# Order of the last value unit, the heads' values and the output units at the end of an mLSTM layer

### What is the reference?

```python
proj = h @ w_in                      # q, k, v, output gate o, gates
sc = einsum('bhtd,bhsd->bhts', q_, k_) * dmat
num = inter * (q_ @ c_st) + einsum('bhts,bhse->bhte', sc, v_)
out = num / maximum(abs(den), exp(-m_t))
...
hs = hs * rsqrt(mean(hs * hs, axis=-1) + EPS)     # per head
hs = hs.reshape(bsz, s, A_V) * head_g
hs = hs * sigmoid(o)
return hs @ w_out
```

### What does the change do?

On TensorE the values of heads 0 to 2 move inside the last value unit, behind the scores of heads 4 and 5; heads 6 and 7 move behind the second output unit. The turns of the groups stand before output unit 0, after unit 1 and after unit 3. ScalarE and VectorE follow: the first group's squares and root stand before `keep_v(1, ...)`, the first group's mean, gate and scale before the scores of heads 6 and 7, and the split of output unit 4 ahead of the second group's rounding.

```diff
 # ScalarE
                 split_hi(ub + M_OUT + 2)
+                head_squares(0)
+                head_sqrt(0)
                 for tt in range(TT):
                     keep_v(1, tt)
-                head_squares(0)
-                head_sqrt(0)
+                og_round(0)
+                split_hi(ub + M_OUT + 3)
                 head_squares(1)
                 head_sqrt(1)
-                og_round(0)
-                split_hi(ub + M_OUT + 3)
+                split_hi(ub + M_OUT + 4)
+                og_round(1)
                 head_squares(2)
                 head_sqrt(2)
-                og_round(1)
-                for u in range(M_OUT + 1, M_UNITS - 1):
+                for u in range(M_OUT + 2, M_UNITS - 1):
+                    if u == M_OUT + 4:
+                        og_round(2)
                     split_hi(ub + u + 3)
-                    if u == M_OUT + 2:
-                        og_round(2)
 # VectorE
                 split_lo(ub + M_OUT + 2)
-                for h in range(4, HEADS):
-                    scores(h)
+                scores(4)
+                scores(5)
                 head_mean(0)
                 head_gate(0)
                 head_scale(0)
+                scores(6)
+                scores(7)
+                og_rest(0)
+                split_lo(ub + M_OUT + 3)
                 head_mean(1)
                 head_gate(1)
                 head_scale(1)
-                og_rest(0)
-                split_lo(ub + M_OUT + 3)
+                split_lo(ub + M_OUT + 4)
+                og_rest(1)
                 head_mean(2)
                 head_gate(2)
                 head_scale(2)
-                og_rest(1)
-                for u in range(M_OUT + 1, M_UNITS - 1):
+                for u in range(M_OUT + 2, M_UNITS - 1):
+                    if u == M_OUT + 4:
+                        og_rest(2)
                     split_lo(ub + u + 3)
-                    if u == M_OUT + 2:
-                        og_rest(2)
 # TensorE
-                v_unit(ub + M_V1[3], 3, lambda: score_pair(4))
+                def early_heads():
+                    score_pair(4)
+                    for h in range(3):
+                        head_values(h)
+
+                v_unit(ub + M_V1[3], 3, early_heads)
                 score_pair(6)
-                for h in range(4):
-                    head_values(h)
+                head_values(3)
+                og_turn(0)
                 pe.wait_ge(v_kept, 2 * TT)
-                for h in range(4, HEADS - 1):
-                    head_values(h)
-                og_turn(0)
-                head_values(HEADS - 1)
+                head_values(4)
+                head_values(5)
                 for k in range(KT - 2):
                     pe.wait_ge(og_lo, k + 1)
                     out_unit(ub + M_OUT + k, k, XS)
-                    if k == 0:
+                    if k == 1:
+                        head_values(6)
+                        head_values(7)
                         og_turn(1)
-                    if k == 2:
+                    if k == 3:
                         og_turn(2)
```

### What did one profiled run look like?

The page is one execution under the profiler, slowest core; times in us unless marked ns, Lnnn a source line. Parts: engine busy times, 40 slices in busy tenths (PEclk is TensorE's granted clock), DMA queues, the critical chain, the costliest instruction groups (busy, mean ns, idle before and its releaser), DMA issues.

```text
span 846.3 us, 9658 instructions; the slowest of 8 cores (843.2 to 846.3 us)
## 1 busy us (share of the span) xinstructions
PE 802.7 (95%) x3623; PEld 646.8 (76%) x3623; DVE 554.2 (65%) x694; ACT 467.6 (55%) x659; POOL 4.2 (0%) x20
## 2 busy tenths in 40 slices
PE   5999999999999999979999998999899998879995
PEld 4888888888888888868988886888688887656662
DVE  4575444444443222248795578999889998688886
ACT  5452222222223222334549368888798888777865
POOL 0000000000000000000000001000000000000000
PEclk9999999999999999999999999999999999989998
DMA  7523233323334233342647978999999999999992
GB/s 205 174 76 102 97 100 100 100 99 100 100 87 118 88 96 110 100 141 85 206 168 206 286 233 258 323 336 321 336 319 335 320 330 316 335 321 333 330 318 72
DMA packets 50799, 170.95 MB, mean 202 GB/s; under 512 B 5432, under 2 KB 8760, under 8 KB 50752
## 3 DMA queue, kind: packets, MB, share of 16 engines
q1 hardware_dynamic: 50752, 170.33, 63.1%
HBM read 170.05 MB, written 0.26 MB: 201 GB/s over the span
## 4 chain that ended last, share of the span: by engine, by line
PE 86%; DVE 6%; ACT 3%; DMA 3%; issue 1%; SPq 0%; DVEq 0%; ACTq 0%
PE ps L1661 77%; PE ps L1667 3%; DMA deep_x_lo<-stream 2%; DVE w_lo L1138 2%; PE ps L1962 2%; ACT w_hi L709 1%; PE ps L1774 1%; PE ps L1980 1%; DVE xt L1470 1%; DMA consts<-consts_in 1%; PE ps L1788 1%; DVE tail_lo L1138 1%; DVE xs_lo L1510 0%; DVE fold L1532 0%; ACT b_p L1060 0%
## 5 line engine op out<-in xcount | busy, mean ns | idle before, releaser
L1138 DVE TENSOR_TENSOR w_lo<-raw,w_hi 128x1024 fp32r<-128x1024 f32 (+1 forms) x113 | 133.7, 1203 | 82.7 <-ACT w_hi L709 81.7
L1661 PE MATMUL ps<-x_hi,w_hi 128*128 128x512 f32 (+1 forms) x416 | 160.4, 386 | 12.4 <-DVE x_lo L1165 12.3
L1661 PE MATMUL ps<-x_hi,w_lo 128*128 128x512 f32 (+1 forms) x416 | 159.7, 384 | 0.0
L1661 PE MATMUL ps<-x_lo,w_hi 128*128 128x512 f32 (+1 forms) x416 | 159.5, 383 | 0.0
L709 ACT ACTIVATE w_hi<-raw 128x1024 fp32r<-128x1024 f32 (+1 forms) x113 | 114.8, 1041 | 77.8 <-PE ps L1661 73.0
L1661 PEld LDWEIGHTS ps<-x_hi,w_hi 128*128 128x128 f32 x416 | 79.1, 190 | 28.1 <-issue 12.9
L1661 PEld LDWEIGHTS ps<-x_lo,w_hi 128*128 128x128 f32 x416 | 79.2, 190 | 15.4
L1661 PEld LDWEIGHTS ps<-x_hi,w_lo 128*128 128x128 f32 x416 | 79.2, 191 | 15.2
L1661 PE MATMUL ps<-w_hi,xs_hi 128*128 128x512 f32 (+1 forms) x180 | 72.9, 405 | 4.1 <-DVE xs_lo L1510 2.3
L1661 PE MATMUL ps<-w_hi,xs_lo 128*128 128x512 f32 (+1 forms) x180 | 70.4, 391 | 0.0
L1219 DVE TENSOR_TENSOR tb<-ps,rs 128x512 f32<-128x512 f32 x22 | 15.2, 689 | 84.2 <-PE ps L1661 84.2
(11 more groups left out here) (277 smaller groups left out, 1438.4 us busy)
## 6 DMA issues: line engine op xcount, KB each, us to landing
raw<-stream SPq DMA_DIRECT2D x69, 512.0 KB, 8.4
deep_mix<-stream SPq DMA_DIRECT2D x54, 512.0 KB, 18.5
raw<-gate_up SPq DMA_DIRECT2D x41, 512.0 KB, 4.2
deep_x<-stream SPq DMA_DIRECT2D x36, 512.0 KB, 18.5
deep_x_hi<-stream SPq DMA_DIRECT2D x36, 512.0 KB, 18.5
deep_x_lo<-stream SPq DMA_DIRECT2D x36, 512.0 KB, 18.6
spare<-stream SPq DMA_DIRECT2D x18, 512.0 KB, 18.5
raw<-down SPq DMA_DIRECT2D x16, 512.0 KB, 3.7
```

The costliest lines, as they stand in the source:

```text
L1138: dve.tensor_tensor(lo[:, at, cols], src[:, cols], hi[:, at, cols].bitcast(F32), ALU.subtract).then_inc(lo_split, 1)
L1661: ins = pe.matmul(dst, lhs, rhs, start=start and n == 0, stop=stop and n == 2)
```

### How long did it take before?

| | us |
|---|---|
| median of 3 runs | 851.31 |
| lowest, highest | 849.32, 920.18 |
| profiled execution, its own time | 848.14 |
| span of its slowest core (core 7) | 846.3 |
| TensorE busy in it | 802.7 (95%) |
| VectorE, ScalarE busy in it | 554.2 (65%), 467.6 (55%) |

### What was predicted before the run?

TensorE was taken to bound the kernel, with waits of 1.15 and 0.60 us. The first goes, the second grows, so the last pair starts 0.3 to 0.4 us later than 506.56: 851.5 us forecast, range 848.4 to 854.

### What happened to the run time?

Change in run time: +0.34%.

The changed kernel takes 852.95 us (median of 20 runs) against 850.19 us before: 1.0034 times as long, with a 95% interval of 1.0023 to 1.0045. That is some 2.8 us more, small but clear of the noise, and inside the forecast range (848.4 to 854). Three of the 20 runs of either kernel, in which the cores of a die ran at a lower clock and the time was 3% or more longer, are left out of the ratio.

A forecast was written before the change was run, and what follows sets the result against it.

The forecast's parts named there:

- The first wait goes: TensorE's 1.15 us idle before output unit 0, for the first head's low part, should vanish; unit 0 starts near 493.8, not 496.87.
- The short wait forecast before the first turn: On TensorE, the first group's turn was to come with about 0.3 us of wait for the scores of head 7.
- The wait before the last pair of output units grows through the chain on ScalarE and VectorE: TensorE's 0.60 us wait there grows to 1.5: third root near 501.5, VectorE's last low split done at 506.8, against 506.41.
- the 1.75 us of both old waits: TensorE's waits of 1.15 us before output unit 0 and 0.60 before the last pair: all that a reordering can give back.
- nothing else on the way to the last pair changes: Unwritten in the sum: only engine chains set the last pair's start, 0.3 to 0.4 us later than 506.56; no late weights.
- one microsecond here is one at the end: With DMA engines and TensorE fully busy afterwards, this stage's gain or loss reaches the end about one for one, no more.

### Why was the prediction right in its total and wrong in its account?

The main cause of the measured 2.8 us: the weights (512 KB) of the last output unit land late, because the change holds back the six 512 KB loads that are requested ahead of them for the next feed-forward, and TensorE's wait for them is followed by a lower clock. They landed 8.9 to 12.2 us after their issue on the eight cores, against 3.5 to 4.9 before. With that unit requested third in line instead of seventh, and all else as the change has it, they landed after 3.1 to 5.1 us and the kernel took 849.89 us, 1.0001 times the kernel before. With those six loads alone held back in the kernel before, it took 851.76 us, 1.0019 times (1.0003 to 1.0034). With only the values of heads 0 to 2 moved inside the last value unit of the kernel before, it took 851.48 us, 1.0011 times (0.9997 to 1.0026), with longer waits in the trace but no difference that the time shows for certain.

*The first wait goes: right.* The prediction had the 1.15 us wait before the first output unit vanish and that unit start at 493.8 us. No such wait is left on any core, and the unit starts at 493.73 on core 7. The short wait forecast before the first turn is not in the list either; a similar one of 0.41 us stands before the third.

*The wait before the last pair of output units grows through the chain on ScalarE and VectorE: right in kind, a little large in size.* The root of the third group of heads was forecast at 501.5 us and came at 501.35; VectorE's low split of the last unit's weights was to end at 506.8, and with the last unit's weights requested early the last pair started at 506.73, against 506.56 before (core 7 in each case). TensorE then waited 1.16 to 1.19 us on every core, for 1.5 forecast. So the removed and the new wait nearly cancel, and the ratio of 1.0001 is the reordering's own worth. Whether no order could give back more than the 1.75 us of both old waits, as the prediction said, no run here tests.

*That nothing else on the way to the last pair changes: wrong.* This is the step that failed, and it was not written as a term at all: the sum ran through the engines' chains and took every weight unit as landed. Putting three heads' values (2.7 us from their first matmul to the next unit's) inside the last value unit moved the end of that unit, and with it the release of the buffers behind it. The loads for the next feed-forward went out at 489.19 instead of 486.48 us, the DMA engines stood at a share of 0.09 from 486 to 490 and at 0.99 from 496 to 506, and ScalarE waited 0.3 to 3.6 us for the last unit, where it had waited nowhere before. TensorE's wait before the last pair became 1.2 to 4.6 us.

The Trainium skill (DMA: Bandwidth & Descriptors, Queues, rings and completion order) says that each DMA engine takes the descriptors of a ring in the order of the ring. The trace agrees as far as it goes: a load requested at 495.34 us behind four loads for the next feed-forward issued from 490.78 on was waited for until 507.60, while one requested at 495.39 ahead of those four was there when ScalarE came for it at 503.89, on core 7 of either run. From issue to landing the first took 12.2 us and the second 5.1. The two do not show the order by themselves: the loads ahead of the second had landed by 495.1, and loads that only share the DMA engines could look alike.

*That one microsecond here is one at the end: not so, for the clock.* The granted clock fell under 1.00 on six of eight cores behind the wait. The shares can be read from the cores' stages: against 58.5 us with the last unit's weights requested early (from the first matmul of the heads' scores to the first turn in the next feed-forward), the changed kernel's eight stages were 3.4 us longer in the mean (61.9), of which the longer wait before the pair is 1.2 (mean of the eight waits 2.39, less 1.17). The other 2.2 us come behind it, where 512-column matmuls start 0.43 us apart instead of 0.23 (core 7, from 510.62). The two cores whose clock stayed at 1.00 lost only 0.1 and 0.3 us against themselves with those weights early. With eight more matmuls put into the wait (852.93 us, 1.0028 times) the clock fell all the same on six cores, so no run parts the two shares. The Trainium skill (TensorE: Matmul & The Clock Gate, What's actually happening) has two levels, 2.4 GHz for an array that has been busy and 1.2 GHz for one that has not. The rows agree in that work ran slower after idle time; read by those two levels, a stretch at 0.56 to 0.88 of full speed is a mixture of both.

In the other direction, part of the stage's loss was given back. Core 7 was 7.0 us late at the first matmul of the last feed-forward that takes its weights unsplit (768.6 against 761.6 us), but its span was only 3.3 us longer (849.6 against 846.3); between 800 and 846 us its clock was 1.00 against 0.92, though the work of that stretch is not the same in both. Nothing was tried on that. The runs' times say the same for all cores: over the 17 runs of the changed kernel behind the ratio the eight cores' spans have a mean of 847.1 us and the slowest of them 851.2, and over 41 such runs of the kernel before, taken with the experiments, 845.9 and 848.3. So a core lost 1.2 us in the mean, and the 2.8 us are those of the slowest of eight.

Thus the forecast time of 851.5 us was 1.4 us low and within its range, and it called for no visible change where a change of 0.34% was measured. Luck had a part in that. The forecast stood 0.2 us above a time before of 851.31 us (three runs), which was itself 1.1 us above the 850.19 of 20 runs; as a step from the kernel before it was 0.2 us where 2.8 were measured, and the range, taken as steps from -2.9 to +2.7 us, would just have missed. What was forecast of the engines was nearly right; the loss came from a queue that the sum left out.

### What carries over to other kernels?

When work is put inside a unit, ask which buffers that unit frees at its end, and which loads wait in line for them: a load needed soon, requested behind loads needed much later, inherits their delay. Before reordering engines, list for each weight unit when it is requested, how many bytes stand ahead of it, and when it is wanted; the cure here was to move one request ahead of four, which brought the loss back to nothing and no gain beyond it. A wait on TensorE is to be priced with the clock behind it, not by its length alone.

### What was not expected of the hardware?

- Filling the wait did not save the clock. With eight matmuls (1.97 us) put into the changed kernel's wait before the last pair of output units, core 1 waited only 0.40 us before the last pair, less than its 0.58 us in the kernel before, and its clock still fell to 0.89 and 0.82 in the next two stretches, behind the 1.82 us wait that follows in all these kernels. The two cores on which that work covered the whole wait kept their clock, but on them the late weights had come within 0.2 us of when they were wanted.
- The length of one wait does not foretell the fall. With the six loads held back in the kernel before, a core that waited 1.20 us before the pair had its clock fall to 0.76, and another that waited 1.51 kept 1.00; in the changed kernel 1.43 us was still free and 1.90 was not. What decides between them stays open.
- The bytes ahead of a load do not give its whole delay. Core 7 of the changed kernel requested the first of the six loads at 489.19 us; 29 GB/s flowed from 490 to 492, then 410 from 492 to 494, and that load landed 4.8 us after its issue, against 5.0 in the kernel before, so it was not slower for the still stretch ahead of it. Why the last output unit's weights, with seven loads of 512 KB (3.7 MB) up to and with them, were still not there at 504 is not fully accounted for: by an estimate from these rows, 3.7 MB from 492 on at 297 GB/s would end near 504.4, and they landed at 507.5. The next load, requested at 498.45, shared the DMA engines with it, which was not tried apart.
